# Raw gates with late wide sigmoids, tables loaded ahead, and transposes inside a projection, in the last stage of a decoder layer

### What does this kernel compute?

```python
y_a = (rmsnorm(o_a) * silu(a_z)) @ w_br_a          # recurrent branch
o_b = softmax_merge(local attention, 3 groups x 4 heads)
y_b = o_b @ w_br_b                                  # local branch
h = sigmoid(gate_a) * y_a + sigmoid(gate_b) * y_b
x = layer_norm(ALPHA * x + h @ w_mix_out)
x = layer_norm(ALPHA * x + cross_attention(x, mem)) # 4 heads, 256 memory tokens
x = layer_norm(ALPHA * x + (silu(x @ w1) * (x @ w3)) @ w2)
```

### Which lines change?

`gate` writes the raw products of the four gate halves (`Copy`), and two activations of 1024 columns apply the sigmoid after the last head's copies; VectorE waits for them by a new semaphore `gated`. The Silu of `z1` moves ahead of the first exponential. `table_of` runs a function on one column, at five places. In `project_beside` the first two turns of the transposes move from ahead of the projection to after its second unit, and the third from there to after the third unit. In the norm, the first half is finished before the second half is begun.

```diff
@@ TensorE
                                      lambda x, m: x[:, m, :]).then_inc(k.w_used, 1)
-                        if i == 1 and middle is not None:
-                            middle()
+                        if middle is not None and i in middle:
+                            middle[i]()
...
                 def project_beside(name, hh, xh, xl, **kw):
 
-                    turn_p(hh, 0)
-                    turn_p(hh, 1)
-                    project(name, xh, xl, middle=lambda: turn_p(hh, 2), **kw)
+                    def first():
+                        turn_p(hh, 0)
+                        turn_p(hh, 1)
+                    project(name, xh, xl, middle={1: first, 2: lambda: turn_p(hh, 2)}, **kw)
                     values(hh)
...
-                        project(f"ff{j}", th, tl, middle=(lambda: turn_g(j - 1)) if j else None, turned=None if j else "x2")
+                        project(f"ff{j}", th, tl, middle={1: lambda: turn_g(j - 1)} if j else None, turned=None if j else "x2")
@@ ScalarE
+                def table_of(func):
+                    act.activation(unused[:, :], k.one_col[:, :], func)
+
...
                 gate("z0", z[:, H0], ACT.Silu)
-                splits(LAST_UNIT["z1"] + OWN_SLOTS - 1)
+                gate("z1", z[:, H1], ACT.Silu)
                 exps(0)
-                gate("z1", z[:, H1], ACT.Silu)
...
-                gate("ga0", ga[:, H0], ACT.Sigmoid)
+                gate("ga0", ga[:, H0], ACT.Copy)
...
-                gate("ga1", ga[:, H1], ACT.Sigmoid)
+                gate("ga1", ga[:, H1], ACT.Copy)
...
-                gate("gb0", gb[:, H0], ACT.Sigmoid)
+                gate("gb0", gb[:, H0], ACT.Copy)
...
-                gate("gb1", gb[:, H1], ACT.Sigmoid, ahead=4)
+                gate("gb1", gb[:, H1], ACT.Copy, ahead=4)
                 high_halves("oa", th)
                 splits(LAST_UNIT["gb1"] + OWN_SLOTS - 1)
                 copy_p(3)
+                for i, (t, name) in enumerate(((ga, "ga"), (gb, "gb"))):
+                    for n in range(2):
+                        act.wait_ge(pj_free(f"{name}{n}"), PJ_USE[f"{name}{n}"] // 2 + 1)
+                    act.activation(t[:, :], t[:, :], ACT.Sigmoid).then_inc(s.gated, 1)
                 splits(LAST_UNIT["ya0"] + OWN_SLOTS - 1)
...
                 high_halves("h", th)
+                table_of(ACT.Sqrt)
                 copy_xv()
...
                         high_halves("x1", th)
+                        table_of(ACT.Exp)
...
+                table_of(ACT.Sqrt)
                 high_halves("o", th)
                 splits(LAST_UNIT["xo1"] + OWN_SLOTS - 1)
                 deviation(1)
+                table_of(ACT.Silu)
                 high_halves("x2", th)
...
+                table_of(ACT.Sqrt)
                 deviation(2)
@@ VectorE
                             dve.reciprocal(rs[:, i:i + 1], rs[:, i:i + 1]).then_inc(s.lnrs_done, 1)
-                    dve.wait_ge(s.lnrs_done, i + 1)
-                    for n, h in enumerate(halves):
+                        dve.wait_ge(s.lnrs_done, i + 1)
                         dve.wait_ge(s.gained, 2 * i + n + 1)
...
-                    dve.wait_ge(pj_free(f"ga{i}"), PJ_USE[f"ga{i}"] // 2 + 1)
+                    dve.wait_ge(s.gated, 1)
...
-                    dve.wait_ge(pj_free(f"gb{i}"), PJ_USE[f"gb{i}"] // 2 + 1)
+                    dve.wait_ge(s.gated, 2)
```

More of the change, by code:

```diff
@@ L1535, in own_places @@
         bst, mv = sb("bst", [P, 3, 12]), sb("mv", [P, 3, 2])
-        rs = sb("rs", [P, 3])
+        rs, unused = sb("rs", [P, 3]), sb("unused", [P, 1])
         mx, nm, l, rl = (sb(n, [P, HG]) for n in ("mx", "nm", "l", "rl"))
@@ L1574, in own_places @@
         s.mx_done = sem("op_mx_done")
+        s.gated = sem("op_gated")
         s.nm_done = sem("op_nm_done")
```

### Where does the old version spend its time?

How to read it: one execution, slowest core, us unless ns; L and a number is a source line. 1 busy time by engine, 2 the same in 40 slices (tenths; PEclk the granted TensorE clock), 3 DMA queues, 4 the chain that set the end, 5 groups by cost and what they waited for, 6 DMA issues and landing times. The chain is left out here.

```text
span 970.0 us, 16600 instructions; the slowest of 8 cores (958.1 to 970.0 us)
## 1 busy us (share of the span) xinstructions
PE 892.9 (92%) x5232; PEld 755.8 (78%) x5232; DVE 627.4 (65%) x976; ACT 513.6 (53%) x910; POOL 62.0 (6%) x68
## 2 busy tenths in 40 slices
PE   5999999999999999999788999997698899979996
PEld 4878888888888888888676789975487698758884
DVE  4456665855658466574742836766685786488987
ACT  5255444554455544445543336555695576557774
POOL 0020020200102010020200000002020000000000
PEclk9999999999999999999999999999799899989999
DMA  8140100100010010100001535555764999379993
GB/s 252 46 121 12 44 22 24 43 23 23 23 45 22 24 29 16 45 23 23 1 1 42 179 108 171 174 173 160 237 198 151 314 318 309 121 259 322 326 322 137
DMA packets 34114, 118.49 MB, mean 122 GB/s; under 512 B 4208, under 2 KB 5616, under 8 KB 34032
## 3 DMA queue, kind: packets, MB, share of 16 engines
q1 hardware_dynamic: 33024, 113.78, 36.0%
q0 software_dynamic: 1008, 3.67, 1.6%
HBM read 116.91 MB, written 0.52 MB: 121 GB/s over the span
## 5 line engine op out<-in xcount | busy, mean ns | idle before, releaser
L219 DVE TENSOR_TENSOR wlo<-raw,whi 128x1024 fp32r<-128x1024 f32 x115 | 145.1, 1282 | 62.5 <-ACT whi L214 60.4
L214 ACT ACTIVATE whi<-raw 128x1024 fp32r<-128x1024 f32 x115 | 118.7, 1053 | 27.3 <-DMA raw<-in_weights 17.3
L224 PE MATMUL PP<-xh,whi 128*128 128x512 f32 (+2 forms) x320 | 125.9, 393 | 2.1 <-ACTq L1178 2.1
L226 PE MATMUL PP<-xh,wlo 128*128 128x512 f32 (+2 forms) x320 | 116.3, 363 | 0.0
L225 PE MATMUL PP<-xl,whi 128*128 128x512 f32 (+2 forms) x320 | 116.0, 363 | 0.0
L245 PE MATMUL PP<-whi,xh 128*128 128x512 f32 x166 | 69.6, 419 | 8.5 <-DVE wlo L219 5.6
L226 PEld LDWEIGHTS PP<-xh,wlo 128*128 128x128 f32 x320 | 60.9, 190 | 9.8
L224 PEld LDWEIGHTS PP<-xh,whi 128*128 128x128 f32 x320 | 61.3, 191 | 8.9 <-issue 2.2
L246 PE MATMUL PP<-wlo,xh 128*128 128x512 f32 x166 | 66.8, 403 | 0.0
L247 PE MATMUL PP<-whi,xl 128*128 128x512 f32 x166 | 66.8, 402 | 0.0
L225 PEld LDWEIGHTS PP<-xl,whi 128*128 128x128 f32 x320 | 61.4, 192 | 6.2
(11 more groups left out here) (397 smaller groups left out, 2092.0 us busy)
## 6 DMA issues: line engine op xcount, KB each, us to landing
raw<-in_weights SPq DMA_DIRECT2D x153, 512.0 KB, 5.5
pr<-in_weights SPq DMA_DIRECT2D x20, 512.0 KB, 9.7
oa<-in_weights SPq DMA_DIRECT2D x10, 512.0 KB, 8.4
qT<-in_weights SPq DMA_DIRECT2D x10, 512.0 KB, 8.9
ga<-in_weights SPq DMA_DIRECT2D x10, 512.0 KB, 8.6
xn<-in_x_frame SPq DMA_DIRECT2D x8, 512.0 KB, 13.1
turned_p<-in_ln_g POOLq DMA_DIRECT2D x3, 512.0 KB, 7.0
turned_p<-in_ln_b POOLq DMA_DIRECT2D x3, 512.0 KB, 10.2
```

The source lines that it names most:

```text
L214: act.activation(split_part(k, u, 0), tiles(k.raw[raw_slot(u)]), ACT.Copy).then_inc(k.w_rounded, 1)
L219: dve.tensor_tensor(split_part(k, u, 1), tiles(k.raw[raw_slot(u)]), split_part(k, u, 0).bitcast(F32), ALU.subtract).then_inc(k.w_split, 1)
L224: pe.matmul(out, w_hi, x_hi, start=first, stop=False)
L226: return pe.matmul(out, w_lo, x_hi, start=False, stop=last)
```

### How long did it take before?

| What | before |
|---|---|
| median of 3 runs (lowest to highest) | 972.68 us (971.99 to 972.83) |
| the profiled execution, its own time | 972.97 us |
| its span, slowest core (all: 958.1 to 970.0) | 970.0 us |
| PE busy | 892.9 us (92%) |
| DVE busy | 627.4 us (65%) |
| ACT busy | 513.6 us (53%) |
| HBM traffic | 121 GB/s over the span |

### What was expected?

TensorE waiting for ScalarE's alternating table loads was taken as the limit where the change acts, with TensorE-bound steps after; 9.5 + 0.8 + 1 = 11.3 us saved, 962 us predicted, range 958 to 967.5 us.

### Faster or slower?

The edit saved 0.99% of the run time.

| What | before | changed |
|---|---|---|
| median of all executions in the comparison | 972.75 us | 962.83 us |
| ratio, with its 95% interval | | 0.9901 (0.9889 to 0.9914) |
| the profiled execution, its own time | 972.97 us | 962.29 us |
| its span, slowest core (all) | 970.0 us (958.1 to 970.0) | 960.0 us (950.8 to 960.0) |

What follows compares the result with a forecast made beforehand.

Steps and rivals of the forecast that it cites:

- The first wait: Start of the last stage: TensorE's 5.75 us wait filled by two projection units; head 0's product with values about 5.8 us earlier.
- The next heads: Head loop after head 0's product with values: steps are TensorE-bound and keep the gain of about 5.8 us.
- The wait for the recurrent output: At 733.46 us TensorE waits 3.34 us; two fewer ScalarE loads and a projection before the local transposes save about 4 us.
- The weight stream: Nearly idle at 742 to 748 us, waiting for free slots; restarts earlier with TensorE, passing on 9.5 of 9.8 us.
- The norms: Middle norm about 1 us from finishing its first half sooner; last norm about 0.8 us from the preloaded square root.
- The sum: Whole kernel: 9.5 us passed on, 0.8 us last norm and 1 us middle norm make 11.3 us.
- The way to the other side: Late copies stall each of four heads about 3 us and the stream restarts later: about 974 us; slower given 0.05.

### Why was the prediction right, and where its steps were off?

**The outcome.** Forecast were 962 us and a range of 958 to 967.5; measured were 962.83 us against 972.75, a ratio of 0.9901 (0.9889 to 0.9914).

**The main cause** is that ScalarE no longer switches tables in the head loop. Before, exponentials took turns with Silu and sigmoid there, and a load of 1.28 us stood ahead of each of them, nine between 688 and 732 us; the changed kernel has one. The change made the product of the last head with its values start 9.6 us earlier, counted from the stage's first scores. With seven loads alone put back, in the changed order, that product fell back by 6.8 us and the kernel took 967.5 us, 2.3 us below the kernel before instead of 9.6. With the gates alone changed, the product came 8.8 us earlier and the kernel took 963.3 us against 970.4. The loads did not cost alike at every head: put back, one of them cost 1.5 us ahead of head 0's product and two about 5.3 us between those of heads 2 and 3, and the four in between less than 1 us. The Trainium skill, in "ScalarE: Activation LUTs", section "Table sets: the hidden batching unit", says to batch activation calls by set and not by function; these runs agree, with those 6.8 us.

**The first wait.** The forecast was that ScalarE is late with the first exponential because its tables alternate, that the projection's first two units run in that wait as their weights land, and that head 0's product with its values comes 5.8 us earlier. It came 5.7 us earlier (30.90 instead of 36.64 us after the first scores), but two of these steps were off, so that the agreement is in part luck. First, the exponential came no earlier. In the trace of before it stands behind the rounding of a unit that landed late, and then behind its own load:

```profile
687.64 1.06 ACT L214 ACTIVATE xh<-raw 128x1024 fp32r<-128x1024 f32 x1 [0.94 <-DMA raw<-in_weights]
688.71 1.28 ACT L1877 ACT_TABLE_LOAD   x1
690.01 1.36 ACT L1877 ACTIVATE pr<-pr,nm 128x1280 f32<-128x1280 f32 x1
...
699.40 0.59 ACT L1889 ACTIVATE turned_p<-TR 128x512 f32<-128x512 f32 x1
```

and in the changed kernel it has the same place:

```profile
690.01 1.37 ACT L1879 ACTIVATE pr<-pr,nm 128x1280 f32<-128x1280 f32 x1
...
695.64 0.58 ACT L1891 ACTIVATE turned_p<-TR 128x512 f32<-128x512 f32 x1
```

Over the eight cores the exponential starts 22.9 us after the first scores, before 22.8. What came earlier is the work behind it, the first copy of the transposes at 695.64 instead of 699.40 us (28.5 instead of 32.2 after the first scores, in the medians), because the Silu and the two loads ahead of Silu and gate no longer stand in between. Second, the projection's first two units do not start as their weights land. They start when the Silu of the second gate half of the recurrent branch frees their PSUM bank; in the changed kernel that Silu runs at 688.11 us and TensorE starts at 688.84. With the transposes moved but the Silu left behind the exponential, TensorE waited until 694.13 us and the kernel took 972.4 us against 970.4, no gain. So the place of the transposes was no saving of its own. With the gates changed it is worth 1.6 us at head 0; at head 3 it is 0.9 us, about what two traces of the same head loop differ by (0.8 us), and whether any of it reaches the end is open. Of the 5.7 us, then, about 1.5 went with the load ahead of the gate and 1.6 with the place of the transposes; the rest was not separated. Likely parts of it are the early Silu with its load, and TensorE's clock, which in the trace of before was 0.54 from 691.5 to 697.0 us and 0.50 from 700.1 to 703.2, and in that of after 1.00 from 690 to 700 us.

**The next heads** were forecast to keep that gain, and they did: head 1 has 5.6 us and head 2 5.5.

**The wait for the recurrent output** was forecast to give 4 us, from two loads fewer and from a projection that starts ahead of the local transposes; from head 1 to head 3 the gain grew from 5.6 to 9.6 us. All of it comes between heads 2 and 3, 15.0 to 16.0 us before on the eight cores and 11.6 after, and all of it comes from ScalarE: with the gates alone changed, and with all changed but the transposes, that stretch is 11.7 us; with the transposes alone moved it is 16.1 to 17.3 us, and with the loads alone put back 16.1 to 17.5. The other half of the step, the projection's place, was worth 0.1 us there. Part of the 4 us is TensorE's clock, which this step left out: before, TensorE waited 3.34 and 0.33 us there and ran the next unit in 2.56 us (735.16 to 737.72) at a granted clock near 0.5 (busy us of PE, PEld, DVE, ACT, POOL; granted clock, DMA share, GB/s):

```profile
735.10:737.70 2.60, 2.60 (x8) 2.09 (x8) 1.87 (x3) 0.88 (x2) 0.00 (x0) 0.53 0.30 76
```

With the loads put back, it waited 4.67 us and ran the next two units at 0.50 (1.2 GHz) in 5.26 us. In the changed kernel it waited 1.61 us, kept 1.00 (2.4 GHz) and took 2.85 us for the two.

**The weight stream** was forecast to restart earlier and to pass on 9.5 of 9.8 us. It did restart earlier (the request that ends its pause goes out at 737.90 us instead of 746.15), and of 9.6 us 8.4 were left at the cross-attention's output. That term is 1.1 us too large. The wide sigmoids do not explain the loss, for without them the stretch behind the head loop was as long (26.2 us); what does is not settled, and it is within the spread between cores (from the head loop's end to the cross-attention's output 96.9 to 100.9 us before, 95.9 to 101.4 after).

**The norms.** For the middle norm 1 us was forecast, from its first half finished sooner, and 1.1 us came (19.1 to 18.0 us). About half of it is the table loaded ahead, which the forecast left out here: in the trace of before the reciprocal waits 0.53 us for ScalarE behind a load (859.58 us), and in that of after not at all. For the last norm 0.8 us was forecast and 0.5 us came (5.8 to 5.3): the 0.90 us wait is gone, but with the first half finished at once dependent operations stand next to each other, and from the reciprocal to the last operation's end it takes 2.61 us instead of 2.14.

**The sum** of the measured terms is 8.4 + 1.1 + 0.5 = 10.0 us, against 11.3 forecast (which would give 961.4 us; 962 was said) and 9.6 measured by the ratio. Another 0.5 us, which the prediction did not have, came between the middle norm and the last product (9.5 to 10.0 us of gain); no run tells what it is, and it is within what two traces differ by.

**The way to the other side**, late copies stalling each head by 3 us, did not come about: with ScalarE free of loads, the third turn of head 0 waited 0.85 us and that of head 1 0.57, and the product of head 0 behind it not at all.

### What carries over to other kernels?

Where an engine that is only half busy on average works in a loop, look at its sequence there, and at which waits end on it: ScalarE was busy 53% of the kernel, and seven loads were worth 6.8 us, but only at the two places where TensorE waited for ScalarE; in the two heads between they mostly hid. Copy out raw and apply the function later in one wide call, where it delays nobody: 3.4 us of late sigmoids cost nothing that could be seen. Before moving work into a wait, look for the buffer that the moved work needs: the transposes' new place gave no shorter time until the Silu that frees the bank had moved as well.

### What did the runs show of the hardware?

A switch of tables costs little more than the load's own 1.28 us. With the loads back, the one-column sigmoid behind a load starts 2.36 us after the rounding ahead of it (719.44 and 717.08 us); without a load the next operation starts after 0.95 us, so a switch costs 1.41 us. The Trainium skill, in "ScalarE: Activation LUTs", section "What ACT_TABLE_LOAD costs", gives 1283 ns for the load, with which the trace agrees, and about 2.66 us for the whole switch; the measurement here is the smaller one, and it decides.

A wait can cost TensorE more than its length: behind 4.67 us of idling the granted clock was 0.50 for the next two units, 2.4 us on top, and behind 1.61 us it stayed 1.00. The length of the wait alone does not tell which: in the trace of before the clock stayed 1.00 behind 2.92 us of idling (677.9 to 683.4 us), and in that of after, at the same place, it was 0.50 behind 2.96 us (677.9 to 681 us).
